# The second delta head's substitution on VectorE, and the first one split between the front and the delta stage

### What does this kernel compute?

```python
lower = jnp.where(strict, jnp.einsum('nbhid,nbhjd->nbhij', k_beta, kc) * decay, 0.0)
eye = jnp.eye(cq, dtype=lower.dtype)
t_inv = lax.linalg.triangular_solve(lower + eye, jnp.broadcast_to(eye, lower.shape), left_side=True, lower=True, unit_diagonal=True)
u = t_inv @ v_beta
w = t_inv @ (k_beta * jnp.exp(g_cs)[..., None])
```

### Which lines change?

GpSimd ends the front after 41 of head 0's 63 operations and does the other 22 in the delta stage; the store of head 0's inverse moves there too. VectorE does all of head 1's substitution, in six parts between its other work of body 2, with a buffer and a semaphore of its own. The first operation of a substitution, which writes the identity, stands ahead of the wait for the head's blocks. VectorE waits at the start of the stage until the identity has been loaded again. The clearing of `x` comes after head 0's rest.

```diff
--- before.py
+++ after.py
@@ -161,6 +161,8 @@
 NB = P // B
 HB = B // 2
 LN = 2 * (B - 1) + 1
+IN_FRONT = 2 * 20 + 1
+BY_VECTOR = (1,)
 U = NT + NW
 DIRS = (range(0, NT), range(NT, U))
 QUADS = ((0, 0, 4), (0, 4, NT), (1, NT, U))
@@ -226,7 +228,8 @@
         self.s_nf = self.sem("diagonal_done")
         self.s_lo = self.sem("lo")
         self.s_li = self.sem("li")
-        self.s_ln = self.sem("ln")
+        self.s_ln = self.sem("ln_gpsimd")
+        self.s_lv = self.sem("ln_vector")
         self.s_go = self.sem("go")
         self.s_xi = self.sem("xi")
 
@@ -373,7 +376,7 @@
     def load_blocks():
         act.wait_ge(delta.s_lo, h * 16 + 16)
         if h > 1:
-            act.wait_ge(delta.s_ln, (h - 1) * LN)
+            wait_substituted(act, delta, h - 2)
         for half in range(2):
             act.dma_start(delta.low[ROWS * half:ROWS * (half + 1), h % 2, :, :],
                           delta.low_d[:, :, :, :].rearrange("x b r k -> (x b) r k")).then_inc(delta.s_li, 16)
@@ -422,27 +425,41 @@
             (11, decayed, 0), (12, decayed, 1), (15, decayed, 2)]
 
 
-def substitute(pool, delta, h):
-    q = h % 2
+def by_same_engine(h):
+    return sum((n in BY_VECTOR) == (h in BY_VECTOR) for n in range(h))
+
+
+def wait_substituted(eng, delta, h):
+    if h in BY_VECTOR:
+        eng.wait_ge(delta.s_lv, (by_same_engine(h) + 1) * LN)
+    else:
+        eng.wait_ge(delta.s_ln, (by_same_engine(h) + 1) * LN)
+
+
+def substitute(eng, delta, h, signal, tmp, first=0, last=LN):
+
+    q, before = h % 2, by_same_engine(h) * LN
     one = delta.mem["ones"][0:2 * ROWS, 0:1].unsqueeze(1).broadcast_to([2 * ROWS, B, HB])
-    pool.wait_ge(delta.s_li, h * 32 + 32)
-    if h > 1:
-        pool.wait_ge(delta.s_go, (h - 1) * 32)
-    pool.tensor_tensor(delta.inv[:, q], delta.inv0[:, :, :], one, ALU.mult).then_inc(delta.s_ln, 1)
-    for s in range(1, LN):
+    for s in range(first, last):
+        if s == 0:
+            if h > 1:
+                eng.wait_ge(delta.s_go, (h - 1) * 32)
+            eng.tensor_tensor(delta.inv[:, q], delta.inv0[:, :, :], one, ALU.mult).then_inc(signal, 1)
+            eng.wait_ge(delta.s_li, h * 32 + 32)
+            continue
         k, w = (s - 1) // 2, (s - 1) // 4 + 1
         rows, shape = slice(k + 1, B), [2 * ROWS, B - 1 - k, w]
-        pool.wait_ge(delta.s_ln, h * LN + s)
+        eng.wait_ge(signal, before + s)
         if s % 2:
-            pool.tensor_tensor(delta.tmp[:, rows, 0:w], delta.low[:, q, rows, k:k + 1].broadcast_to(shape),
-                               delta.inv[:, q, k:k + 1, 0:w].broadcast_to(shape), ALU.mult).then_inc(delta.s_ln, 1)
+            eng.tensor_tensor(tmp[:, rows, 0:w], delta.low[:, q, rows, k:k + 1].broadcast_to(shape),
+                              delta.inv[:, q, k:k + 1, 0:w].broadcast_to(shape), ALU.mult).then_inc(signal, 1)
         else:
-            pool.tensor_tensor(delta.inv[:, q, rows, 0:w], delta.inv[:, q, rows, 0:w], delta.tmp[:, rows, 0:w],
-                               ALU.subtract).then_inc(delta.s_ln, 1)
+            eng.tensor_tensor(delta.inv[:, q, rows, 0:w], delta.inv[:, q, rows, 0:w], tmp[:, rows, 0:w],
+                              ALU.subtract).then_inc(signal, 1)
 
 
 def store_inverses(sp, delta, h):
-    sp.wait_ge(delta.s_ln, (h + 1) * LN)
+    wait_substituted(sp, delta, h)
     sp.sem_inc(delta.s_sp, 1)
     if h > 0:
         sp.wait_ge(delta.s_xi, h * 16)
@@ -780,7 +797,6 @@
                         load_window(0)
                         sp.wait_ge(s_rows, 16)
                         load_rows(0)
-                store_inverses(sp, delta, 0)
 
             @block.gpsimd
             def _(pool):
@@ -897,7 +913,7 @@
                 pool.wait_ge(s_diag, NW * QS)
                 pool.wait_ge(s_oxe, NO * QS)
                 pool.wait_ge(s_skip, QS)
-                substitute(pool, delta, 0)
+                substitute(pool, delta, 0, delta.s_ln, delta.tmp, 0, IN_FRONT)
 
             @block.tensor
             def _(pe):
@@ -1554,6 +1570,7 @@
     ACT_PREP = (4, 0, 2, 3, 7, 8, 8, 8, 11, 11, 12, 12, 12, 16)
     ACT_FINISH = (3, 3, 3, 3, 6, 7, 7, 8, 9, 11, 16, 19, 19, 19)
     DVE_PREP = (8, 8, 9, 11, 14, 14, 26)
+    DVE_SOLVE = (8, 8, 9, 9, 11, 11)
     DVE_FINISH = (1, 15, 17, 20, 20, 24)
     with ExitStack() as ctx:
         ph = Phase(nc, ctx, "gd")
@@ -1574,6 +1591,7 @@
         xs = sb("xs", [P, 2, U, 2, HB])
         t64, y6 = sb("t64", [P, NT, 64]), sb("y6", [P, NT, 64])
         delta.am, delta.ed = sb("am", [P, 2, 4, P]), sb("ed", [P, 2, 4, P])
+        delta.vtmp = spare[0:2 * ROWS, NW * P:NW * P + B * HB].rearrange("p (r m) -> p r m", r=B)
         delta.tmp, delta.inv0 = sb("tmp", [2 * ROWS, B, HB]), sb("inv0", [2 * ROWS, B, HB])
         mask5 = sb("mask5", [P, P])
         st = sb("st", [P, 2, 2, P])
@@ -1681,6 +1699,7 @@
                     elif hf == GDN_H - 2:
                         store_inverses(sp, delta, GDN_H - 1)
                         load_inverses(GDN_H - 1)
+                store_inverses(sp, delta, 0)
                 load_inverses(0)
                 sp.dma_start(first_slab, A["w_out"][0]).then_inc(s_first, 16)
                 stages(sp, body)
@@ -1688,19 +1707,19 @@
 
             @block.gpsimd
             def _(pool):
-                pool.memset(mask5[:, :], 0.0)
-                pool.memset(x[:, :, :], 0.0).then_inc(s_pre, 1)
+                pool.memset(mask5[:, :], 0.0).then_inc(s_pre, 1)
                 pool.wait_ge(s_pre, 1)
                 for b in range(NB):
                     c = (b ^ 1) * B
                     pool.memset(mask5[b * B:(b + 1) * B, c:c + B], 1.0).then_inc(s_pre, 1)
                 pool.wait_ge(s_pre, 5)
+                substitute(pool, delta, 0, delta.s_ln, delta.tmp, IN_FRONT)
+                pool.memset(x[:, :, :], 0.0).then_inc(s_pre, 1)
+
+                def body(hp, hf, ho, hw):
+                    if hp is not None and hp not in BY_VECTOR:
+                        substitute(pool, delta, hp, delta.s_ln, delta.tmp)
                 pool.wait_ge(delta.s_i0, 32)
-                substitute(pool, delta, 1)
-
-                def body(hp, hf, ho, hw):
-                    if hp is not None:
-                        substitute(pool, delta, hp)
                 stages(pool, body)
 
             @block.tensor
@@ -1866,7 +1885,6 @@
 
             @block.scalar
             def _(act):
-                act.wait_ge(s_pre, 5)
 
                 def finish(h):
                     r = h % UTS if h is not None else 0
@@ -1875,6 +1893,8 @@
                         if b == 0:
                             if h > 0:
                                 act.wait_ge(s_pu6, h * 2)
+                            else:
+                                act.wait_ge(s_pre, 6)
                             act.wait_ge(delta.s_xi, h * 16 + 16)
                         q = slice(b * B, (b + 1) * B)
                         act.activation(x[q, :, b * B:(b + 1) * B].rearrange("p u (m s) -> p u s m", s=2),
@@ -1945,6 +1965,7 @@
 
             @block.vector
             def _(dve):
+                dve.wait_ge(delta.s_i0, 32)
                 unit_length(dve, delta, BEGUN)
                 dve.tensor_scalar(nein[:, :, :], mem["ein"][:, :, H0:], -1.0, None, ALU.mult).then_inc(s_prv, 1)
                 for t, c in ((slice(0, NW), 2 * GDN_H), (slice(NW, NT), GDN_H)):
@@ -2065,11 +2086,16 @@
                     if hp is not None:
                         prep.append((0, next_unit_length, hp + 1))
                     prep, fin = placed(prep, DVE_PREP[:len(prep)]), placed(fin, DVE_FINISH)
+                    hs = hf + 1 if hf is not None and hf + 1 in BY_VECTOR else None
+                    parts = len(DVE_SOLVE)
+                    solve = [(at, substitute, dve, delta, hs, delta.s_lv, delta.vtmp, LN * n // parts, LN * (n + 1) // parts)
+                             for n, at in enumerate(DVE_SOLVE)]
 
                     def between(i, gap):
                         at = DVE_STEP * i + gap
                         slots(prep, at, at + 1, hp)
                         slots(fin, at, at + 1, hf)
+                        slots(solve, at, at + 1, hs)
                     for i in range(STEPS_):
                         j = i - 1
                         scan = hw is not None and 0 <= j < NW
```

### Where does the old version spend its time?

One profiled execution on the slowest core, in us unless ns is written; L12 is line 12 of the kernel. 1 busy time (PEld: TensorE's weight loads), 2 busy tenths in 40 slices (PEclk: granted clock), 3 DMA queues, 4 the chain that ended last, 5 costly groups with the idle time before them and its releaser, 6 DMA issues. The chain is left out here.

```text
span 1470.0 us, 21416 instructions; the slowest of 8 cores (1448.9 to 1470.0 us)
## 1 busy us (share of the span) xinstructions
PE 1315.0 (89%) x7939; PEld 1186.5 (81%) x7939; DVE 876.8 (60%) x1704; ACT 690.3 (47%) x1290; POOL 537.5 (37%) x686
## 2 busy tenths in 40 slices
PE   7899889989989899668978889879999999797997
PEld 7899889989989888557867777769899988574785
DVE  3767969879698654546856456562222222525896
ACT  4464536657443566545655334223333332124784
POOL 0001323534423008787878403543555555000000
PEclk9999999999999999789999897989999999899899
DMA  8234253152412452323232105333333331392890
GB/s 255 96 103 141 80 140 116 55 161 77 140 58 69 129 176 66 92 60 64 59 74 45 25 1 214 108 141 140 115 120 138 117 141 58 128 354 70 295 371 27
DMA packets 124973, 177.15 MB, mean 121 GB/s; under 512 B 49974, under 2 KB 107990, under 8 KB 113734
## 3 DMA queue, kind: packets, MB, share of 16 engines
q1 hardware_dynamic: 78918, 153.44, 32.6%
q10 hardware_dynamic: 45952, 22.34, 5.2%
HBM read 154.35 MB, written 21.41 MB: 120 GB/s over the span
## 5 line engine op out<-in xcount | busy, mean ns | idle before, releaser
L1470 DVE SCALAR_TENSOR_TENSOR begun<-begun 128x128 f32<-128x128 f32 (+1 forms) x664 | 257.3, 456 | 34.5 <-ACT begun L1174 29.4
L111 PE MATMUL ps<-in_xh,in_wh 128*128 128x330 f32 (+3 forms) x752 | 251.2, 336 | 9.8 <-DVE in_wl L1298 9.8
L112 PE MATMUL ps<-in_xl,in_wh 128*128 128x330 f32 (+3 forms) x752 | 242.7, 325 | 0.0
L113 PE MATMUL ps<-in_xh,in_wl 128*128 128x330 f32 (+3 forms) x752 | 242.5, 324 | 0.0
L2606 DVE TENSOR_TENSOR xown<-xown_t 128x384 f32<-128x384 f32 x32 | 46.6, 1456 | 193.4 <-ACT xown_t L2516 193.3
L2304 POOL TENSOR_TENSOR l_wl<-raw,l_wh 128x2048 fp32r<-128x2048 f32 x26 | 122.5, 4715 | 105.8 <-ACT l_wh L2483 105.8
L111 PEld LDWEIGHTS ps<-in_xh,in_wh 128*128 128x128 f32 (+2 forms) x752 | 142.2, 189 | 10.6 <-DVE in_wl L1298 9.8
L112 PEld LDWEIGHTS ps<-in_xl,in_wh 128*128 128x128 f32 (+2 forms) x752 | 142.3, 189 | 0.8
L113 PEld LDWEIGHTS ps<-in_xh,in_wl 128*128 128x128 f32 (+2 forms) x752 | 141.6, 188 | 0.3
L440 POOL TENSOR_TENSOR begun<-begun,gd_tmp 88x126 f32<-88x126 f32 (+22 forms) x217 | 94.1, 434 | 17.0
L437 POOL TENSOR_TENSOR gd_tmp<-begun 88x126 f32<-88x126 f32 (+22 forms) x217 | 87.1, 402 | 17.0
(11 more groups left out here) (400 smaller groups left out, 3258.3 us busy)
## 6 DMA issues: line engine op xcount, KB each, us to landing
l_w<-arg_w SPq DMA_DIRECT2D x16, 2048.0 KB, 12.1
raw<-arg_w_in SPq DMA_DIRECT2D x25, 1024.0 KB, 6.7
raw<-arg_w SPq DMA_DIRECT2D x21, 1024.0 KB, 4.9
scr<-begun ACTq DMA_DIRECT2D x52, 256.0 KB, 2.3
l_raw<-arg_w SPq DMA_DIRECT2D x11, 1024.0 KB, 5.0
xt<-rows SPq DMA_DIRECT2D x8, 768.0 KB, 9.2
raw<-arg_w_out SPq DMA_DIRECT2D x6, 1024.0 KB, 5.4
xt<-scr SPq DMA_DIRECT2D x11, 512.0 KB, 5.1
```

What stands on the lines that cost most here:

```text
L111: pe.matmul(out, wh, xh, start=first, stop=False)
L112: pe.matmul(out, wh, xl, start=False, stop=False)
L113: return pe.matmul(out, wl, xh, start=False, stop=last)
L1470: ins = dve.scalar_tensor_tensor(out=out, in0=src, scalar=weight(v, j), in1=out, op0=ALU.mult, op1=ALU.add)
```

### How long did it take before?

| | us |
|---|---|
| median of 3 runs | 1470.78 (1469.17 to 1471.89) |
| the profiled execution, its time | 1471.69 |
| its span, slowest core (core 2) | 1470.0 |
| TensorE busy (share of the span) | 1315.0 (89%) |
| VectorE busy | 876.8 (60%) |
| ScalarE busy | 690.3 (47%) |
| GpSimd busy | 537.5 (37%) |
| TensorE idle for the reloaded inverses, over the delta stage | 33.5, 5 times |
| ScalarE idle for them | 47.5, 8 times |
| GpSimd's idle before head 4's and head 6's first operation | 3.66 and 3.59 |

### Faster or slower?

The edit hardly moved the run time (+0.34%).

The changed kernel takes 1475.49 us (median of 20 runs) against 1471.34 us before (20 runs). The ratio is 1.0034, 95% interval 1.0019 to 1.0048: slower by about 5 us. Runs in which one die ran at a lower clock are left out of the ratio.

What follows compares the result with a forecast made beforehand. GpSimd was taken to bound the delta stage's first part. Head 2's start +1.9 us, less 3.3 us from the early identity, gave -1.4 us: 1469.3 us, range 1465.5 to 1473.5.

Steps and rivals of the forecast that it cites:

- GpSimd's queue: First part of the delta stage: GpSimd solves heads 1, 2, 3 back to back, idle only before heads 4 and 6, 3.6 us.
- VectorE's price: Head 1's substitution on VectorE: 0.3 us an operation at a mean of 90 elements, 19 us for 63.
- fit before head 0's exponentials: Two thirds of VectorE's 63 operations fit there; the last 21, about 6 us, stand between decay products head 2's blocks need.
- The forecast's sum: +1.9 us for head 2's later start against 3.3 us saved by the early identity: -1.4 us.
- +1.9 us for head 2's start: Head 2's substitution on GpSimd starts at 632 instead of 630.2, as its blocks land near 632.
- 606.0, 18.7 and 6: Head 0 placed about 606, blocks' load 18.7 us after placing, last 21 VectorE operations about 6 us; load forecast about 629.4.
- 2.2 us for heads 4 and 6: Identity written ahead of the wait for blocks: 1.1 us saved each for heads 2, 4 and 6, 3.3 in all.
- The other side: VectorE's chain at 0.4 us an operation or in head 0's way: head 2's blocks land near 638, kernel 1475.5 us.

### Why was the prediction wrong?

I forecast 1469.3 us, -1.4 us, within 0.2% most likely; measured was 1475.49 us against 1471.34, a ratio of 1.0034 (about +5 us). Times below that name no core and no span count from the moment a core issued the load of head 1's blocks, and are medians of the cores.

**The main cause:** the 63 operations that VectorE took over stand ahead of, and between, the decay products that head 2's blocks are made from. Head 2's chain on GpSimd therefore began 61.3 us after the load of head 1's blocks where it had begun at 52.6. With head 0's split undone and VectorE's chain left in its place it still began at 60.9; with the split kept and only the chain's last third moved behind those products it began at 54.0. With the split undone and two thirds of the chain behind them it began at 48.3, and that kernel's ratio was 0.9998 (0.9978 to 1.0019), where the changed one beside it had 1.0034 (1.0018 to 1.0049). That kernel differs from the changed one in both points, so for the chain's place alone the start of head 2 is shown, and its share of the 5 us isn't. The split isn't free either: with the split alone, nothing on VectorE and head 1 back on GpSimd, head 2's chain began at 59.0, behind the rest of head 0 and all of head 1 in GpSimd's queue.

Point by point:

- **What bounds the part.** The forecast named GpSimd's queue, with head 2's start as the point where a shift enters. For a late start that held: it went on to the stage's end (8.7 us at head 2, 4.7 at head 7's store). For an early one it didn't: with head 2 4.3 us sooner than before, GpSimd waited for head 3's blocks, and head 7's store stood at 249.9 against 249.5.
- **VectorE's price.** Forecast 0.3 us an operation and 19 us in all; measured 7.0, 6.7 and 5.5 us for the three thirds, 19.2 us. Right. Also right: that the last third, about 6 us, stands between the decay products. Put behind them, with nothing else changed, head 2's chain began at 54.0 in place of 61.3.
- **Two thirds "fit before head 0's exponentials": true only by accident.** (They are head 2's exponentials; ScalarE computes them once head 0 is placed.) Head 0 was placed so late (32.0 against 20.6) that VectorE waited 2.3 us. With head 0 whole in the front, the product waited for VectorE: on one core the exponentials came from 605.95 us of the span, the product at 615.58. Two delays lay side by side. The first decay product came at 30.0 before and at 41.0 in the changed kernel, but also at 40.7 with the chain alone and at 40.9 with the split alone. So undoing the split gave head 2 back only 0.4 us. The forecast's sum went by the split's placing plus the last third and never asked what the chain alone would do.
- **The step that failed first: +1.9 us for head 2's start.** Its parts were too small in three places. (1) The stage was to open 5.6 us sooner; on the profiled core GpSimd trailed by 2 us more than on most, and the median core gained 3.4. VectorE's start, which was to gain 3 us, gained 0.9 on the median core (15.2 to 14.3). (2) The 22 moved operations and the mask were to take 9.5 us "with no VectorE pass beside them"; they took 12.3 (585.64 to 597.9 us of the span on one core), as two passes of VectorE held GpSimd up, 1.30 and 1.61 us for operations of about 0.4. (3) The blocks were to land some 2.6 us after their load's issue; GpSimd began 6.4 us after it (54.9 to 61.3). With the 512 KB load of head 1's values moved behind it, it was 3.8. So head 0 was placed 11.4 us later (forecast 6.7) and the blocks' load was issued 15.5 us later (forecast 11.4). The forecast's own terms for that load, 606.0, 18.7 and 6, add up to 630.7 and not to 629.4. Net of the identity written early, the forecast start was 0.8 us late; measured, 8.7.
- **What came back.** The forecast gave 2.2 us for heads 4 and 6, whose identity no longer stands behind the wait for their blocks. Between head 2's start and head 7's store the delay shrank by 4.0 us, from 8.7 to 4.7. GpSimd's waits before heads 4 and 6, medians of the cores' sums, fell by as much, from 7.0 us to 3.0. The early identity can account for 2.2 of it, two operations of 1.1 us; the other 1.8 no run takes apart, it may be waiting that a late GpSimd no longer had to do.
- **The other side.** The forecast gave slower by over 0.2% only 0.15, at 1475.5 us, near what was measured. Its condition was VectorE's chain at 0.4 us an operation or in the way of head 0; the chain was no slower than forecast. It was in the way, of head 2's decay products. That the figure fits is in part luck.

The slowed GpSimd operations bear out a rule of the Trainium skill, "SBUF — State Buffer", section "SBUF: two separate sides": a VectorE operation with two SBUF inputs and a GpSimd operation that reads SBUF take turns at a shared port, and whoever starts first keeps it for the whole instruction. The trace of one core agrees in both directions: GpSimd's 1.61 us operation (from 591.54) ended at 593.15, 0.2 us after VectorE's pass that ended at 592.94. VectorE's 88x115 operation, begun at 603.30 beside GpSimd's 1.04 us one of 603.27, took 1.14 us in place of 0.28.

```profile
603.27 1.04 POOL L447 TENSOR_TENSOR begun<-gd_inv,ones 88x512 f32<-88x512 f32 x1 [4.15 <-DMA inv<-begun]
603.30 1.14 DVE L457 TENSOR_TENSOR begun<-begun,raw 88x115 f32<-88x115 f32 x1
```

On the loads, the Trainium skill, "DMA: Bandwidth & Descriptors", section "Issuing engines are not separate DMA queues", says that DMAs of different issuing engines run on the same 16 DMA engines and interleave. The trace agrees: the blocks' load was issued by ScalarE and the values' by SyncE, and the first took 6.4 us to reach GpSimd just behind the second, 3.8 with the second held back.

### What carries over to other kernels?

An idle engine isn't free in a stage that runs in order: before work is put on it, ask what stands behind it in its own queue, and which other engine waits for that. If two delays may run side by side, work out what each would do alone; a sum along one of them hides the other, and undoing one of them may give back almost nothing: here either alone put the first decay product at about 41 us in place of 30. And count from an event that the change leaves alone, on all cores: here it showed the 8.7 us at head 2 where the medians of the totals moved by 0.3%.

### What did the runs show of the hardware?

- The substitution's small VectorE operations (88 partitions, two SBUF inputs, each waiting for the one before) take 0.17 us at 16 elements and 0.30 at 136, and start 0.03 us after the last ends; GpSimd's take 0.22 at 16 and 0.44 at 128, and leave 0.08 between them. The whole chain took 19 us on VectorE and 30 to 33 on GpSimd.
- The blocks' load (two of 176 KB) reached its consumer 3.8 us after its issue, and 6.4 us after it when a 512 KB load of another queue had been issued just ahead of it.
- A GpSimd operation of about 0.4 us took 1.6 beside a VectorE pass of 1.85 us, and a VectorE operation of 0.28 us took 1.14 beside one of GpSimd.
